# Head stage of a hybrid decoder layer on eight cores: order of two TensorE steps in the turn of a sample job

### What is the reference?

```python
u = x * (1 + sc1) + sh1
z = u @ w_in                      # pool | q | f | i | out_gate | gate_A | gate_B
# mixer B, 8 heads of 128 channels
f = lb + (1 - lb) * sigmoid(z_f); q = silu(z_q); k = 1 - f; v = z_i
S_t = diag(f_t) S_{t-1} + k_t v_t^T;  o_t = S_t^T q_t        # exact, chunk by chunk
o = o * rsqrt(mean(o^2) + eps) * norm_w * silu(z_og)
merged = sigmoid(gate_A) * (pool_mixer(z_pool) @ w_a) + sigmoid(gate_B) * (o @ w_b)
x = LayerNorm(ALPHA * x + g1 * (merged @ w_out))
x = LayerNorm(ALPHA * x + g2 * SwiGLU(x * (1 + sc2) + sh2))
```

### What was edited?

In a turn whose own job is a sample job (`t == 4`), from job 4 on, TensorE issues the decay product of the next job (tile 0 of the next head, 512 columns) before the transposes and scores of the job before, and no longer behind them. In all other turns the order stays. The last sample job has no next job, so 7 turns change. No other engine's program changes, and neither does the order of the ring.

```diff
@@ -703,9 +703,11 @@
                         mm8(rbank("q", i)[:, :n], qf, 0, UT, c0, n, s["pq"])
                 if it == 1:
                     e.wait_ge(s["setup"], 7)
+                if NHEAD0 <= i < NJ - 1 and t == 4:
+                    decay_in(i + 1)
                 if 0 <= it - 1 < NJ:
                     scores(it - 1)
-                if NHEAD0 <= i < NJ - 1:
+                if NHEAD0 <= i < NJ - 1 and not (t == 4):
                     decay_in(i + 1)
                 if gfill(it, 0) is not None:
                     gate_in(gfill(it, 0))
```

### What does the profiler show before the change?

How to read it: one execution, slowest core, us unless ns; L and a number is a source line. 1 busy time by engine, 2 the same in 40 slices (tenths; PEclk the granted TensorE clock), 3 DMA queues, 4 the chain that set the end, 5 groups by cost and what they waited for, 6 DMA issues and landing times.

```text
span 1270.5 us, 27662 instructions; the slowest of 8 cores (1258.2 to 1270.5 us)
## 1 busy us (share of the span) xinstructions
PE 1165.0 (92%) x9114; PEld 646.5 (51%) x9114; DVE 676.2 (53%) x1413; ACT 567.9 (45%) x957; POOL 247.6 (19%) x213
## 2 busy tenths in 40 slices
PE   0699999999999998899789999999999999999994
PEld 0355555556565555444344454454544444444684
DVE  1477777787877777776435776222222121143555
ACT  3575645454554545352217764143322223533354
POOL 0034243242423244146330000100000001031000
PEclk9899999999999999899999999999999999999997
DMA  8984745637374645629688452142221133723121
GB/s 282 318 264 140 236 133 182 175 140 221 110 213 152 200 131 183 186 75 274 208 270 302 151 167 100 51 166 70 88 76 67 47 112 103 237 84 133 68 84 67
DMA packets 81577, 199.05 MB, mean 157 GB/s; under 512 B 5536, under 2 KB 32416, under 8 KB 70688
## 3 DMA queue, kind: packets, MB, share of 16 engines
q1 hardware_dynamic: 81440, 197.28, 48.3%
HBM read 151.88 MB, written 45.38 MB: 155 GB/s over the span
## 4 chain that ended last, share of the span: by engine, by line
PE 74%; DMA 10%; issue 6%; DVE 5%; ACT 3%; SPq 0%; DVEq 0%; ACTq 0%; POOL 0%; POOLq 0%
PE PS L508 52%; PE PS L832 11%; PE PS L728 3%; DMA arena<-wo 3%; DMA arena<-wada 2%; DVE arena L1098 2%; DVE arena L1099 2%; DMA arena<-wgu 2%; ACT arena L857 1%; DMA arena<-wd 1%; DMA arena<-xT 1%; PE PS L610 1%; PE PS L779 1%; PE PS L769 1%; PE PS L559 1%
## 5 line engine op out<-in xcount | busy, mean ns | idle before, releaser
L508 PE MATMUL PS<-arena 128*128 128x512 bf16 (+1 forms) x4296 | 833.8, 349 | 19.7 <-ACT arena L857 10.0
L508 PEld LDWEIGHTS PS<-arena 128*128 128x128 bf16 x4296 | 376.1, 98 | 399.7 <-issue 35.6
L1098 DVE TENSOR_TENSOR arena<-arena,PS 128x512 bf16<-128x512 f32 (+3 forms) x224 | 173.1, 779 | 247.9 <-PE PS L508 210.0
L1099 DVE SCALAR_TENSOR_TENSOR arena<-arena,PS 128x128 f32<-128x128 f32 (+1 forms) x336 | 134.3, 407 | 104.1 <-PE PS L559 39.6
L832 PE MATMUL PS<-arena 128*128 128x512 bf16 (+2 forms) x1056 | 170.0, 319 | 1.0 <-DVE arena L1098 0.7
L1099 DVE SCALAR_TENSOR_TENSOR arena<-PS,arena 128x512 f32<-128x512 f32 (+6 forms) x159 | 100.4, 645 | 131.5 <-PE PS L832 79.6
L857 ACT ACTIVATE arena<-arena 128x2048 bf16<-128x2048 f32 (+3 forms) x64 | 100.1, 1573 | 115.5 <-DMA arena<-wo 38.3
L1069 ACT ACTIVATE arena<-PS 128x512 f32<-128x512 f32 (+1 forms) x110 | 58.1, 532 | 204.8 <-PE PS L508 202.9
L832 PEld LDWEIGHTS PS<-arena 128*128 128x128 bf16 x1056 | 93.6, 98 | 63.6 <-issue 3.0
L1568 POOL CAST arena<-arena 128x2048 bf16<-128x2048 f32 (+2 forms) x52 | 80.7, 1553 | 100.6 <-DMA arena<-wma 67.0
L1647 POOL TENSOR_SCALAR arena<-arena 128x512 f32<-128x512 f32 x32 | 24.1, 768 | 347.8 <-DMA arena<-x1s 347.8
(11 more groups left out here) (91 smaller groups left out, 839.7 us busy)
## 6 DMA issues: line engine op xcount, KB each, us to landing
arena<-wada SPq DMA_DIRECT2D x24, 1024.0 KB, 9.0
arena<-wgu SPq DMA_DIRECT2D x22, 1024.0 KB, 5.0
arena<-win SPq DMA_DIRECT2D x18, 1024.0 KB, 7.9
arena<-gates SPq DMA_DIRECT2D x16, 1088.0 KB, 10.1
gates<-arena SPq DMA_DIRECT2D x64, 256.0 KB, 5.1
arena<-xT SPq DMA_DIRECT2D x6, 2048.0 KB, 15.9
arena<-wd SPq DMA_DIRECT2D x16, 704.0 KB, 4.5
arena<-wmb SPq DMA_DIRECT2D x16, 512.0 KB, 8.2
```

The lines of the kernel that those rows point to most:

```text
L508: i = e.matmul(out, lhsT=wv[:, k, col:col + 128], rhs=act[:, k, c0:c0 + n], start=k == 0, stop=k == kc - 1)
L1098: TT = lambda out, in0, in1, op: e.tensor_tensor(out=out, in0=in0, in1=in1, op=op)
L1099: STT = lambda out, in0, sc, in1, op0, op1: e.scalar_tensor_tensor(out=out, in0=in0, scalar=sc, in1=in1, op0=op0, op1=op1)
```

### How long did it take before?

| what | us |
|---|---|
| median of 3 runs | 1273.33 |
| the profiled execution | 1272.04 |
| its span on the slowest core | 1270.5 |
| spans of the 8 cores | 1258.2 to 1270.5 |
| TensorE matmul busy | 1165.0 (92%) |
| VectorE busy | 676.2 (53%) |
| ScalarE busy | 567.9 (45%) |
| GpSimd busy | 247.6 (19%) |
| chain that ended last: TensorE / DMA | 74% / 10% |

### What happened to the run time?

About level: a run takes 0.29% less time than it did.

| | before | after |
|---|---|---|
| median of 20 runs each, us | 1272.64 | 1268.84 |
| the profiled execution's span, slowest core, us | 1270.5 | 1268.3 |
| from the first to the last transpose, median of 8 cores, us | 441.55 | 437.05 |
| range of that over the 8 cores, us | 441.3 to 442.4 | 436.4 to 438.0 |

The ratio of after to before is 0.9971, with a 95% interval of 0.9963 to 0.998. That is 3.7 us less, between 2.5 and 4.7 us.

The account below looks back on a forecast made before the run. The prediction took TensorE to bound the head stage, with its largest wait there for VectorE's row sums. About 0.8 us per turn, 5.5 us in seven, was to give 1267.5 us, range 1264.0 to 1272.5 us.

Parts of the forecast that it names:

- The main cause: Head stage: TensorE bounds it; its transposes wait 10.9 us in 8 sample turns for VectorE's row-sum reading; the change fills seven.
- What is left of the wait: Sample turns: the decay product's PSUM bank is read late by ScalarE, so some 0.75 of 1.52 us of waiting stays.
- about 0.8 us per turn, 5.5 us in seven: Sample turns, TensorE: transposes and scores end near 382.6 instead of 383.4, the predicted gain per turn and over seven turns.
- nothing takes the gain back: Head stage: VectorE, waiting 2.64 us for state products, comes earlier with TensorE, as do its next row sums; gain stays.
- The slower case: Head stage: later transposes delay ScalarE's key copy, state products and VectorE's chain by 1.8 us, seven times 12.6 us: 1286 us.

### Why was the prediction nearly right, and which step missed?

**The main cause.** The prediction said that TensorE bounds the head stage and that work put into its wait for the row sums shortens it. That held. TensorE's matmuls were busy for 423.5 of the 441 us there, VectorE for 337.0, and in the sample turns TensorE stood still for about 1.5 us because its transposes may not enter PSUM bank 4 before VectorE has read the row sums there. The change puts the decay product of 1.8 us into that wait. TensorE's waits for the row sums fell from 10.9 to 2.2 us, those for ScalarE's reading of the merge-gate products rose from 0.3 to 4.8 us, and the head stage, from the first to the last transpose, became 4.5 us shorter (441.55 to 437.05 us, median of the cores). The whole kernel became 3.7 us faster, 2.5 to 4.7. That the wait was the cause was shown by removing it in another way: with only the row sums read earlier and TensorE's order untouched the stage was 7.9 us shorter, and with both together it was 5.95 us shorter, not the sum of 12.4. The read itself was late because two steps of 17 columns on VectorE took 1.5 us each while GpSimd cast weights: with the seven such steps of that turn behind the row sums, and TensorE's order untouched, the stage was 7.75 us shorter. The Trainium skill, PSUM — Partial Sum Buffer, section "PSUM bank collisions raise a hardware error", has it that two engines must be kept apart by bank and 32-partition quadrant, not by address. No run here tried the transposes without that wait.

**What is left of the wait.** The prediction said that the whole wait isn't won, since the decay product's own bank is read out late by ScalarE. That held. With ScalarE's reading of the merge-gate product (the gate read) moved ahead of its 1.90 us cast of the sample state, on top of the change, the decay product's wait fell from 0.90 to 0.34 us and the stage by another 2.2 us; the same exchange without the change was worth nothing measurable (ratio 1.001, 0.9992 to 1.0028). The Trainium skill, PSUM — Partial Sum Buffer, section "Engine vs sequencer instructions", calls ScalarE's queue a strict FIFO; in the trace the gate read starts right at the end of the cast, though its product had ended 0.7 us before.

**The term that was mis-sized: "about 0.8 us per turn, 5.5 us in seven".** Both factors were off. In a turn in the middle of the stage the wait fell from 1.52 to 0.90 us, so the gain is 0.62 us. The prediction let 0.75 us of waiting stay; from the end of the query product (379.64) to the end of the gate read (380.29) its rows give 0.65 us, and the decay product started 0.25 us after the gate read's end, which makes the 0.90. And the seven changed turns are not seven of the eight waits. The first sample turn had no wait at all before, as VectorE has no steps of the inverse root (of the sums of squares that normalise a head) to do yet in the first head. The first and second sample turn in the kernel before, then the second in the kernel after:

```profile
96.15 0.61 PE L508 MATMUL PS<-arena 128*128 128x128 bf16 x8
96.71 0.38 PE L536 MATMUL PS<-arena 128*128 128x128 bf16 x4
...
152.16 0.38 PE L536 MATMUL PS<-arena 128*128 128x128 bf16 x4 [1.20 <-DVE arena L1103]
```

```profile
151.73 2.33 PE L508 MATMUL PS<-arena 128*128 128x128 bf16 x16
153.90 0.39 PE L536 MATMUL PS<-arena 128*128 128x128 bf16 x4
```

The last sample turn is unchanged; and the eighth wait, 0.64 us at 503.48, is in the turn behind it. So six changed turns had something to win. Five of them won 0.62 us each, 3.1 us together. The second sample turn won its whole 1.20 us: no normalising product (L610) stands in the ring of PSUM banks there yet, so the decay product takes an older bank and waits for nothing. 3.1 and 1.2 make 4.3 us, beside 4.5 measured. The predicted sum was about a quarter too large: 5.5 us lies outside the measured 2.5 to 4.7 us, and 1273.33 less 5.5 would be 1267.8 us, not the 1267.5 that was written. The time of 1268.84 us lies in the range because the range is wider than these errors.

**That nothing takes the gain back.** It held for VectorE: in the turn near 380 us it still waits for TensorE's state products, 1.50 us, and its row sums move with it. ScalarE's copy of the transposed keys, which the change delays against the decay product, did no harm either; it runs from 380.65 to 381.25, and the state products that need it start at 382.38, right behind the merge-gate product. Behind the head stage the profiles scatter more than the gain: from the last transpose to the end a core took 755.4 to 767.0 us before and 755.6 to 768.2 us after. Whether some tenths of the 4.5 us were lost there, the runs don't settle.

**The slower case**, 1286 us by a chain from the late key copy through the state products, didn't occur: TensorE's waits ahead of those products came to 2.5 us in 7 between 100 and 560 us, against 2.6 in 7 before.

### What carries over to other kernels?

When independent work is put into an engine's wait, the gain per turn ends at the next condition of the work that moved, with the time from the end of the releasing instruction to the start of the waiting one added; read that condition's row, and what stands ahead of it in its engine's queue. Count the turns in the timeline one by one: the number in a list of waits need not be the number of turns that the code names. Then ask why the thing waited for is late: here, by the length of the stage, reordering seven tiny steps on another engine gave more than covering the wait, and with the row sums read early the cover was of no use: the stage was then 1.95 us longer with it than without.

### What did the runs show of the hardware?

A VectorE instruction of 17 columns with both inputs in SBUF took 1.50 to 1.54 us instead of 0.16 to 0.17 while GpSimd cast 2048 columns, and ended within 0.03 us of the cast's end; one with a tensor input in PSUM took its usual 0.35 us under the same cast. The Trainium skill, SBUF — State Buffer, section "Who interferes with whom", states that rule: two SBUF inputs contend with a GpSimd instruction that reads SBUF, and the one that comes second is blocked for the whole of the other. The trace agrees, and with all the small steps moved away from the casts the head stage was 7.75 us shorter. One step of 17 columns went the other way: its recorded start is 0.02 us behind the start of the second of GpSimd's two casts (376.73 against 376.71), yet it took 0.16 us, and that cast took 1.94 us, where it took 1.89 us in the first head and with the steps moved away. That the step came first there is not shown, as recorded spans on GpSimd are rough.

Larger instructions are blocked too. A VectorE scan of 512 columns with both inputs in SBUF took 2.61 us, where the same line took 1.21 to 1.23 us in turns in which GpSimd ran nothing beside it. GpSimd's multiplication of 2048 columns ran until 392.34, and the scan ended 1.07 us behind that. GpSimd, then VectorE, in the kernel before:

```profile
388.70 3.64 POOL L1591 TENSOR_TENSOR arena<-arena 128x2048 f32<-128x2048 f32 x1
```

```profile
390.80 2.61 DVE L1167 TENSOR_TENSOR_SCAN arena<-arena 128x512 f32<-128x512 f32 x1
```

Between engines, in the turn shown, TensorE's start followed the end of VectorE's row-sum read by 0.14 us (381.02 to 381.16), and that of ScalarE's gate read by 0.25 us (378.14 to 378.39).
